# Two transformer blocks on one core: 24 of 32 memory projection units done at the start and kept in DRAM

**Profile.** One profiled execution on the slowest core, in us unless ns is written; L12 is line 12 of the kernel. 1 busy time (PEld: TensorE's weight loads), 2 busy tenths in 40 slices (PEclk: granted clock), 3 DMA queues, 4 the chain that ended last, 5 costly groups with the idle time before them and its releaser, 6 DMA issues.

```text
span 3569.9 us, 65570 instructions
## 1 busy us (share of the span) xinstructions
PE 3537.8 (99%) x22726; PEld 3256.2 (91%) x22726; DVE 2590.1 (73%) x4727; ACT 1584.1 (44%) x2206; POOL 1011.8 (28%) x430
## 2 busy tenths in 40 slices
PE   9999999999999999999999999999999999999999
PEld 7888888888888889999999999888899999998887
DVE  7968787877784466665379677888753697668887
ACT  3222323223322355456555555444465655554443
POOL 0000000000000000035688776000167787770000
PEclk9999999999999999999999999999999999999999
DMA  7545444555453334664467666777755576667776
GB/s 257 190 160 172 158 145 138 172 179 156 158 170 106 101 95 123 197 217 133 153 202 239 220 220 222 258 254 252 248 161 157 157 247 216 220 226 249 250 254 212
DMA packets 203269, 682.50 MB, mean 191 GB/s; under 512 B 22497, under 2 KB 24673, under 8 KB 193889
## 3 DMA queue, kind: packets, MB, share of 16 engines
q1 hardware_dynamic: 174162, 570.31, 49.1%
q10 hardware_dynamic: 28944, 109.98, 8.8%
HBM read 643.50 MB, written 36.70 MB: 191 GB/s over the span
## 4 chain that ended last, share of the span: by engine, by line
PE 94%; DVE 3%; ACT 1%; DMA 1%; issue 0%; SPq 0%; DVEq 0%; ACTq 0%
PE bank L615 29%; PE bank L617 29%; PE bank L616 29%; PE bank L1256 2%; PE bank L873 1%; DMA acts_in<-acts_spill 1%; PE bank L851 1%; DVE low L1838 1%; DVE stick L2315 1%; PE bank L718 0%; PE bank L719 0%; PE bank L723 0%; PE bank L663 0%; DMA x<-in_x 0%; PE bank L863 0%
## 5 line engine op out<-in xcount | busy, mean ns | idle before, releaser
L576 POOL TENSOR_TENSOR low<-raw,high 128x1024 fp32r<-128x1024 f32 x426 | 1011.6, 2381 | 2208.5 <-ACT high L1340 1829.4
L1340 ACT ACTIVATE high<-raw 128x1024 fp32r<-128x1024 f32 x1040 | 1092.8, 1056 | 1211.2 <-PE bank L617 867.6
L615 PE MATMUL bank<-h_lo,high 128*128 128x256 f32 (+1 forms) x4080 | 1249.5, 306 | 4.3 <-DVE sb_v L2249 1.6
L616 PE MATMUL bank<-h_hi,high 128*128 128x256 f32 (+1 forms) x4080 | 1246.0, 305 | 0.0
L617 PE MATMUL bank<-h_hi,low 128*128 128x256 f32 (+1 forms) x4080 | 1246.0, 305 | 0.0
L615 PEld LDWEIGHTS bank<-h_lo,high 128*128 128x128 f32 x4080 | 779.7, 191 | 38.9 <-issue 3.1
L616 PEld LDWEIGHTS bank<-h_hi,high 128*128 128x128 f32 x4080 | 779.7, 191 | 32.7 <-issue 0.7
L617 PEld LDWEIGHTS bank<-h_hi,low 128*128 128x128 f32 x4080 | 779.8, 191 | 32.0
L1838 DVE TENSOR_TENSOR low<-raw,high 128x1024 fp32r<-128x1024 f32 x618 | 739.7, 1218 | 21.9 <-ACT high L1340 21.3
L615 PE MATMUL bank<-low,weighed_hi 128*128 128x512 f32 x1024 | 388.8, 380 | 2.4 <-DVE weighed_lo L1838 2.2
L616 PE MATMUL bank<-high,weighed_hi 128*128 128x512 f32 x1024 | 388.1, 379 | 0.0
(11 more groups left out here) (339 smaller groups left out, 4560.6 us busy)
## 6 DMA issues: line engine op xcount, KB each, us to landing
raw<-in_experts SPq DMA_DIRECT2D x512, 512.0 KB, 3.3
raw<-in_w SPq DMA_DIRECT2D x176, 512.0 KB, 4.1
late_raw<-in_mod_late ACTq DMA_DIRECT2D x64, 1024.0 KB, 4.9
acts_spill<-acts_out ACTq DMA_DIRECT2D x128, 256.0 KB, 2.3
acts_in<-acts_spill SPq DMA_DIRECT2D x128, 256.0 KB, 3.5
raw<-in_w_in SPq DMA_DIRECT2D x56, 512.0 KB, 4.2
raw<-in_w SPq DMA_DIRECT2D x64, 384.0 KB, 3.2
raw<-in_w SPq DMA_DIRECT2D x64, 320.0 KB, 3.6
```

The costliest lines, as they stand in the source:

```text
L576: pool.tensor_tensor(low[:, col], raw[:, col], high[:, col].bitcast(f32), ALU.subtract)\
L615: pe.matmul(out, a[0], b[1], start=start, stop=False, **more)
L616: pe.matmul(out, a[0], b[0], start=False, stop=False, **more)
L1340: act.activation(high[:, slot * UNIT:(slot + 1) * UNIT], raw[:, slot * UNIT:(slot + 1) * UNIT], ACT.Copy)\
```

**Starting point.**

- time, median of 3 (the profiled execution's own time is not listed apart): 3571.64 us
- span of the profiled execution: 3569.9 us
- TensorE busy: 3537.8 us (99%)
- VectorE / ScalarE / GpSimd busy: 73% / 44% / 28%
- chain that ended last: TensorE 94%, VectorE 3%, ScalarE 1%, DMA 1%

**Computes.**

```python
def second_block(x, mem, ...):
    for l in range(DEPTH):
        x = x + head_group_mixer(rmsnorm(x, mix_norm[l]), w_in[l], ...)
        x = x + memory_cross_attn(rmsnorm(x, xa_norm[l]), rmsnorm(mem, mem_norm[l]), xa_wq[l], xa_wkv[l], xa_wo[l])
        x = x + peer_ffn(rmsnorm(x, peer_norm[l]), ...)
    return rmsnorm(x, final_norm)

def memory_cross_attn(h, mem_h, wq, wkv, wo):      # mem_h: 256 x 1024
    k, v = jnp.split(mem_h @ wkv, 2, axis=-1)      # wkv: 1024 x 2048
    ...

def head_group_mixer(h, w_in, sb_norm, ret_norm, w_out):
    proj = h @ w_in                                # w_in: 1024 x 3584
    sb_q, sb_k, sb_v, r_q, r_k, r_v, r_g = jnp.split(proj, cuts, axis=-1)
    sb_o = stick_breaking(sb_q, sb_k, sb_v)
    sb_o = merge_heads(head_rmsnorm(sb_o, sb_norm))
    ret_o = retention(rotary(r_q), rotary(r_k), r_v)
    ret_o = merge_heads(head_groupnorm(ret_o, ret_norm)) * silu(r_g)
    return concatenate([sb_o, ret_o]) @ w_out
```

**Modification.**

- The weights of the memory are reordered: per layer 8 units of keys and 4 of values (the first 512 columns), 24 units in all, are the first weights that the program loads, alternating with the 16 modulation units. Four value units per layer stay in the mixer.
- TensorE multiplies these 24 units first, with the memory times its gain but not yet times its inverse norm; the norm is applied when a result leaves its bank. Keys and values are stored to DRAM and loaded back in the mixer.
- GpSimd makes the low parts of the first 28 units.
- All 16 early modulation units go to VectorE (32 products of 128x1024); TensorE's part of them, the spreading of the conditions by TensorE and the fillers before the first hidden layer are gone; the conditions arrive spread over the partitions.
- In the mixer, the two groups of row units (`sb_v`, `r_v`) and the four gate units (`r_g`) of `w_in` move into the places where the memory's units stood; the last four value units follow. The memory's norm is not computed a second time.

```diff
-UNITS_1 = 4 * (2 * KF + 2 * KD * 2) + 24 + 8 + 12 + 8
-UNITS_ROUTED = 28 + 8 + 8 + 16 + 8 + 16 + 4
+MEMORY_FIRST = 2 * (4 + KD)
+UNITS_1 = MEMORY_FIRST + 4 * (2 * KF + 2 * KD * 2) + 24 + 8 + 12 + 8
+UNITS_ROUTED = 28 + 4 + 8 + 8 + 8 + 16 + 4
...
-UNITS_H = 28
+UNITS_H = 20
...
+            mod_used = Tally("mod_used_dve")
+            mod_used.n = JUNK
+            sp.dma_start(vecs2[:, :], io["vecs2"]).then_inc(vecs2_loaded, 16)
+            issue(io["mem_kv"][0])
+            sp.dma_start(first_raw, io["mem"]).then_inc(S["first_loaded"], 16)
+            issue(io["mem_kv"][1])
+            issue(io["mem_kv"][2])
             sp.dma_start(vecs, io["vecs"]).then_inc(cond_loaded, 16)
-            sp.dma_start(cond_row, io["cond_rows"]).then_inc(cond_loaded, 16)
-            for s in range(8):
-                mod_load(s, s)
-            sp.dma_start(consts[:, :], io["consts"]).then_inc(x_loaded, 16)
-            sp.dma_start(x1[:, :, CTX], io["ctx"]).then_inc(x_loaded, 16)
-            sp.dma_start(x1[:, :, LAT], io["x"]).then_inc(x_loaded, 16)
-            by_pe, by_dve = Tally("mod_used_pe"), Tally("mod_used_dve")
-            by_dve.n = JUNK + len(MOD_BY_DVE)
-            for s in range(8):
-                if s in MOD_BY_PE:
-                    sp.wait_ge(S["mod_used_pe"], by_pe.next())
-                else:
-                    sp.wait_ge(S["mod_used_dve"], by_dve.next())
-                mod_load(s, 8 + s)
-            for s in range(SLOTS):
-                issue(io["w13"][s])
-            sp.dma_start(vecs2[:, :], io["vecs2"]).then_inc(loaded, 16)
+            sp.dma_start(cond_rows, io["cond_rows"]).then_inc(cond_loaded, 16)
+            issue(io["mem_kv"][3])
+            sp.dma_start(consts[:, :], io["consts"]).then_inc(consts_loaded, 16)
+            for n in range(EARLY):
+                if n >= 8:
+                    sp.wait_ge(S["mod_used_dve"], mod_used.next(2))
+                mod_load(n % 8, n)
+                issue(io["mem_kv"][SLOTS + n])
+                if n in (6, 8):
+                    part, name = (CTX, "ctx") if n == 6 else (LAT, "x")
+                    sp.dma_start(x1[:, :, part], io[name]).then_inc(x_loaded, 16)
+            for n in range(SLOTS + EARLY, MEMORY_FIRST):
+                issue(io["mem_kv"][n])
...
-                stream(io["xa_kv"], 16, layer * 16)
+                stream(io["xa_v"], 4, layer * 4)
...
+            low_parts(MEMORY_FIRST + SLOTS)
...
-            wait("ones_ready")
-            pe.wait_ge(cond_loaded, 32)
-            for s in range(2):
+            both, whole = slice(0, 512), slice(0, TOK)
+
+            def hidden_layer(cols, side=4):
                 for half in range(2):
-                    col = s * D + half * 512
-                    mm = pe.matmul(ps[2 + 2 * s + half][:, :], ones_row, cond_row[:, col:col + 512], start=True, stop=True)
-                mm.then_inc(S["cond_spread"], 1)
-            wait("cond_ready")
-            cond_v = cond[:, :].rearrange("p (k s) -> p k s", s=2)
-            both = slice(0, 512)
-
-            def mod_products(half, between=None):
-
-                wait("mod_added")
-                for u, s in enumerate(MOD_BY_PE):
-                    pe.wait_ge(mod_full[s], 16 * half + 16)
-                    for k in range(KD):
-                        mm = pe.matmul(ps[half][:, 2 * u:2 * u + 2], mod_raw[:, s * UNIT + k * P:s * UNIT + (k + 1) * P],
-                                       cond_v[:, k, :], start=(k == 0), stop=(k == KD - 1))
-                    mm.then_inc(S["mod_used_pe"], 1)
-                    if between and u == 0:
-                        between()
-
-            def hidden_layer(cols):
-                for half in range(2):
-                    up_tiles(HALF, cols, fresh=(half == 0))
+                    up_tiles(HALF, cols, fresh=(half == 0), side=side)
                     down_tiles(cols)
 
             def ffn(cols):
                 norm(squares1, cols)
                 hidden_layer(cols)
 
-            mod_products(0)
-            pe.wait_ge(x_loaded, 48)
-
-            for k in range(KD):
-                wait("squared")
-                mm = pe.matmul(ps[7][:, :], ones, squares1[:, k, :], start=(k == 0), stop=(k == KD - 1))
-            mm.then_inc(S["row_summed"], 1)
-
-            def first_sums():
-                wait("row_kept")
-                for c in range(4):
-                    mm = pe.matmul(ps[6][:, c:c + 1], sum_row[:, c * P:(c + 1) * P], ones[0:1, 0:1], start=True, stop=True)
-                mm.then_inc(S["summed"], 1)
-
-            mod_products(1, first_sums)
-            norm_scale(both, alone=False)
-            stay_busy(FILL_FIRST, 6)
-
-            wait("mod_added", 2)
-            hidden_layer(both)
+            def first_values(layer, **more):
+                project_rows([ps[n][:, :] for n in range(2)], pair_rows(first_hi[layer], first_lo[layer]), 512, **more)
+
+            def first_keys(layer, behind={}):
+                for c in range(KD):
+                    n = layer * KD + c
+                    if n >= 4:
+                        pe.wait_ge(S["key_kept"], n - 3)
+                    project(ps[key_bank_of(c)][:, 0:TOK], pair(first_hi[layer], first_lo[layer]))
+                    if c in behind:
+                        behind[c]()
+
+            def first_tile(k):
+                wait("split")
+
+            first_values(0, ready=first_tile)
+            T["normed"].next(KD)
+            pe.wait_ge(consts_loaded, 16)
+            norm_sums(first_squares, whole, alone=False)
+            first_keys(0, {0: lambda: norm_scale(whole, alone=False)})
+            wait("split", KD)
+            T["normed"].next(KD)
+            first_keys(1)
+            pe.wait_ge(S["value_kept"], 2)
+            first_values(1, behind={0: lambda: norm_sums(squares1, both, alone=False),
+                                    2: lambda: norm_scale(both, alone=False)})
+            pe.wait_ge(S["key_kept"], 2 * KD)
+            pe.wait_ge(S["value_kept"], 4)
+            hidden_layer(both, side=3)
...
-                to_sbuf(8, h, TOK, between=between_first, ready=tile_scaled, woven=layer > 0)
-                rows_to_sbuf(rows, 512, 2)
-                norm_sums(mem_squares, whole, alone=False)
-                to_sbuf(8, h, TOK)
-                norm_scale(whole, alone=False)
-                rows_to_sbuf(rows, 512, 2, bank=4)
-                to_sbuf(4, h, TOK, rows=2)
-                pe.wait_ge(S["evacuated"], T["evacuated"].value())
+                to_sbuf(16, h, TOK, between=between_first, ready=tile_scaled, woven=layer > 0)
                 kept = T["evacuated"].n
 
-                def memory_keys(c, bank):
-                    project(ps[bank][:, 0:TOK], pair(mem_hi, mem_lo))
-                    T["evacuated"].next()
-                    assert T["evacuated"].n == kept + c + 1
-
-                def keys_kept(c):
-
-                    pe.wait_ge(S["evacuated"], T["evacuated"].at(kept + c + 1))
-
-                def memory_values(half, banks):
-                    project_rows([ps[n][:, :] for n in banks], pair_rows(mem_hi, mem_lo), 512)
-                    T["evacuated"].next(2)
+                def all_kept(n):
+
+                    pe.wait_ge(S["evacuated"], T["evacuated"].at(kept + n))
+
+                def gate_tile(c, bank):
+                    project(ps[bank][:, 0:TOK], h)
 
                 wait("mix_loaded", 16)
...
-                wait("tile_low", KD)
-                T["normed"].next(KD)
-                for c in range(3):
-                    memory_keys(c, 4 + c)
+                project_rows([ps[4 + s] for s in range(2)], rows, 512)
...
-                memory_keys(3, 7)
-                keys_kept(2)
-                memory_keys(4, 6)
+                project_rows([ps[6 + s] for s in range(2)], rows, 512)
 
                 wait("broken")
+                all_kept(2)
...
-                memory_keys(5, 4)
+                gate_tile(0, 4)
                 scale_of_heads(0, 2, (1, 7))
-                memory_keys(6, 5)
+                gate_tile(1, 5)
                 sums_of_heads(16, 1)
-                memory_keys(7, 6)
+                all_kept(5)
+                gate_tile(2, 4)
 
                 scale_of_heads(16, 1, (2, 3))
-                keys_kept(6)
-                memory_values(0, (4, 5))
-                keys_kept(7)
-                memory_values(1, (6, 0))
-                pe.wait_ge(S["evacuated"], T["evacuated"].value(-2))
+                all_kept(6)
+                gate_tile(3, 5)
+                wait("tile_low", KD)
+                T["normed"].next(KD)
+                project_rows([ps[n][:, :] for n in (6, 0)], pair_rows(mem_hi, mem_lo), 512)
+                all_kept(8)
+                T["evacuated"].next(2 + 2 + 4 + 2)
                 wait("mixed_ready")
...
+            first_high(0)
+            act.wait_ge(vecs2_loaded, 16)
+            act.wait_ge(S["first_loaded"], 16)
```

(133 more changed lines are left out.)

262 lines of the change are left out of this document (120 added, 142 removed).

**Estimate beforehand.** The prediction took TensorE to bound the kernel almost everywhere, so weight units outside idle stretches count. It summed 62.6 + 2 - 36 = 29 us gained, giving 3543 us, range 3530 to 3560.

**Effect.** New time over old: 1.0061, so slower.

In paired runs the kernel after took 3594.62 us (median of 4 runs, 3593.91 to 3598.52), the kernel before 3571.59 us (4 runs, 3570.66 to 3576.18). The ratio is 1.0061, with a 95% interval of 1.0047 to 1.0076: slower by 23 us, where 29 us less was forecast.

A forecast was written before the change was run, and what follows sets the result against it.

The forecast's parts named there:

- a gain of 64.6 us in the layers: Both layers' projection and mixer stages: 62.6 us from 24 units leaving the path, plus 2 us from a closed hole.
- 36 us lost at the start: Program start: first hidden matmul moves from 42.99 to 79 us because 24 memory units now precede it.
- A unit costs 2.61 us, 24 units give back 62.6 us, a hole in the mixer 2 more: Each layer's stage drops from 44 units to 32, saving 62.6 us; the hole ahead of the stick-breaking output may close, +2.
- GpSimd makes 27 low parts in 64 us, VectorE works for about 65: Start: low parts at 2.38 us from about 7 us; VectorE's products at 1.22 us plus other work, from 8 us.
- TensorE needs 76 us for its own chain: Start: 24 units, 62.6 us on TensorE from about 10 us, plus norm sums and scales, gives 76.
- The loads need 70 us: Start: loads of about 27 MB take 70 us at 377 GB/s.
- Four chains this close add up to 79: Start: TensorE, GpSimd, VectorE and loads add some waits, putting the first hidden matmul at 79 us.
- The sign: Whole kernel: 29 us gained; chance of faster 0.86, within 0.2% 0.08, slower 0.06.
- The strongest opposing case of the forecast: Start held up to some 100 us, TensorE idle 8 us per layer before output projection: 3582 us; slower overall given 0.06.

**Why the prediction was wrong.**

**The main cause.** The forecast was a gain of 64.6 us in the layers less 36 us lost at the start, and the start cost 84.7. The first hidden matmul, forecast at 79 us, came at 127.70. The largest single part of that is a cost which the forecast did not have: VectorE instructions with both operands in SBUF and GpSimd's subtractions slow each other. The 32 early modulation products on VectorE (128x1024), priced at 1.22 us, took 2.25 us on average: 16 of them 3.02 to 3.40, when a subtraction ran beside them, and 16 still 1.20 to 1.22. Over the start this put 33.0 us on the products (32 x 1.03), 9.9 us on the memory's low parts (16 x 0.62) and 5.9 us on the squares' sums, VectorE's part in x's norm (6 x 0.98). VectorE, forecast to be busy for 65 us, was busy for 111 of the 127.7. With GpSimd's subtractions given to VectorE, 34.0 us of work more for it, the first hidden matmul still came 17.3 us sooner (110.42). With only the first of the two condition vectors put into PSUM, so that 16 of the 32 products read one operand there, the start came to 104.98 us and the kernel to 3575.35 us, a ratio of 1.0005 (0.9996 to 1.0015), instead of 3594.62 and 1.0061.

**Step by step.**

- *A unit costs 2.61 us, 24 units give back 62.6 us, a hole in the mixer 2 more.* The 62.6 were right: the kernel after is 85.2 us behind at the end of the first block and 22.5 at the end of the second layer's mixer, 62.7 less. The 2 us did not come. In the mixer TensorE's listed waits were 2.9 us a layer before and 4.8 after: the multiplications by a mask that run beside GpSimd's subtractions are now others, with a tile behind them that TensorE waits for (1310 ns for 128x256, against 418 in the kernel before). Ending GpSimd's part in each layer four units sooner only moved the slow masks (the others then took 1979 ns, TensorE waited 4.2 us) and the kernel took 3596.88 us.
- *GpSimd makes 27 low parts in 64 us, VectorE works for about 65.* This is the step that failed first. The durations of single instructions were averages over the whole kernel before, where the other engine hardly slows them, and were added up for a stretch in which both run most of the time. GpSimd took 80.9 us (28 subtractions, 2.90 each on average), VectorE 111. The kernel before already showed it: in its mixer, masks of the same 128x256 took 1229 ns with GpSimd busy and 418 with it idle. Two equal shapes with a threefold difference are what to look for before two engines are put side by side.
- *TensorE needs 76 us for its own chain.* Too short as well, by some 20 us. With the products left out the first hidden matmul came at 98.53 us, and with GpSimd silent too (its subtractions on VectorE) at 98.96. About 22 us of waits for the first tile of the memory, the first low parts, the norms and the end of the chain stood where the forecast had 13.4 (10 us for the arrival, the rest for sums and scales). And behind two of the waits, of 2.9 and 3.0 us, the next 10 and 7 matmuls of 512 columns were 0.43 us apart instead of 0.216, with TensorE at the lower clock of 1.2 GHz. With matmuls that compute nothing put into these two waits the first hidden matmul came at 94.32 instead of 98.96.
- *The loads need 70 us.* Near: from 10 to 50 us they ran at 340 to 413 GB/s with a DMA share of 0.92 to 1.02, and the share fell to 0.37 after 70 us. None of TensorE's listed waits in the start ended with them directly. With the products left out the share was 1.00 to 1.05 from 10 to 70 us and ScalarE waited 27.4 us for units to land, so there the loads may be a part of what held TensorE.
- *Four chains this close add up to 79.* The margin of 3 us over the longest chain was far too thin. Chains that hand tiles to each other did not overlap perfectly: with the memory's values computed first and both condition vectors in PSUM, 29 of the 32 products took 1214 ns and GpSimd's subtractions 2450, so that hardly a price was wrong any more, and the start still took 102.98 us.

**How the 49 us of the miss divide.** From 79 to 98.5 us (19.5) is what the start takes even with the products left out, TensorE's own chain with its waits and perhaps the loads; from 98.5 to 127.7 (29.2) is the products beside GpSimd, their own length included. Of the second part 22.7 went by moving one operand of 16 products, and 25.4 with the squares' sums moved too and two modulation units put behind the memory's norm.

**The sign.** It took both errors, the slowing and the chain of TensorE that was put some 20 us too short. By the same sum a start at 79 us would have gained, and with the products left out, so that only the second error was there, the kernel took 3567.92 us (measured once) beside 3574.62. With half of the products and the squares' sums freed of GpSimd the start takes 102.27 us, a loss of 59.3 against 62.7 gained: 3572.43 us, a ratio of 0.9991 (0.9981 to 1.0000). That is a tie; what makes it 23 us slower is, for some 20 of them, the slowing between the two engines. The strongest opposing case of the forecast had a start at 100 us, because engines wait on each other, and that part of it came out; it did not have the slowing, and the 8 us of idle time in each layer that it had beside came to 4.8 us of listed waits.

**What stays open.** None of the runs with all work done began its first hidden layer before 102 us, so the idea is at best a tie as far as tried. Fewer units at the start (one layer's 12, for instance) were not tried. Of the some 20 us that the start takes beyond the forecast even without the products, only 4.6 are assigned, to the lower clock behind two waits; how much of the rest is the loads and their order, and how much the hand-overs, is open.

**What to carry to other kernels.**

Before work is put on VectorE beside a busy GpSimd, look in the trace for equal shapes of different length, and price both engines' instructions as they run together. Where one operand could lie in PSUM, the conflict was gone for that instruction. A start that is full of short hand-overs should be forecast by its waits and by the clock behind them, not by the busiest chain plus a few microseconds. Moving work from a full place to an idle one gains only what the idle place really has to give: here 63 us gained in the layers needed 59 us of start at best.

**What the runs showed of the hardware.**

- VectorE and GpSimd slow each other when VectorE reads two operands from SBUF: a 128x1024 float32 product with accumulation took 3.02 to 3.40 us beside a chain of 128x1024 GpSimd subtractions and 1.22 alone (2.54 to 2.90 in the kernel before, beside eight added subtractions); a three-operand 128x256 instruction 1102 ns on average, 483 alone; GpSimd's own subtraction 2.90 us, 2.38 alone. A product of 3.37 us lasts as long as its own 1.22 us and most of one subtraction (2.38), which fits engines that take turns. "SBUF — State Buffer" of the Trainium skill says as much in its section "SBUF: two separate sides": of a VectorE instruction with two SBUF inputs and a GpSimd one that reads SBUF, the first to start holds the port pair to its end. The trace agrees (3.37 us against 1.22).
- One operand in PSUM ends it: 1207 ns for the products from a bank, next to 2140 ns for the same products from SBUF, in turn in the same stretch. "SBUF — State Buffer" of the Trainium skill has this rule in its section "Who interferes with whom": a VectorE instruction with at most one SBUF input, outside its two-port modes, does not contend with GpSimd. The trace agrees (1207 ns against 1.22 us alone).
- It takes little GpSimd work: eight subtractions that feed nothing, 21.2 us in all, added to the start of the kernel before, moved its first hidden matmul by 8.2 us and its time by a ratio of 1.0026 (1.0015 to 1.0037).
- With the products left out and GpSimd silent, two waits of about 3 us on TensorE cost more than themselves: 10 and 7 matmuls of 512 columns followed at 0.43 us instead of 0.216, with a granted clock of 0.75 from 80 to 90 us. With twelve filler matmuls in each of the two waits the clock there was 1.00 and the start 4.6 us shorter. Behind the first of the waits stood the norm's sums, for 3.07 us, and the matmuls behind these still started 0.43 us apart.
